# Rows of the MLP turned by DMA, one softmax normalisation per chunk, and two squares later in the prefix

**Trace summary.** One profiled execution on the slowest core, in us unless ns is written; L12 is line 12 of the kernel. 1 busy time (PEld: TensorE's weight loads), 2 busy tenths in 40 slices (PEclk: granted clock), 3 DMA queues, 4 the chain that ended last, 5 costly groups with the idle time before them and its releaser, 6 DMA issues.

```text
span 2140.5 us, 50451 instructions; the slowest of 8 cores (2130.3 to 2140.5 us)
## 1 busy us (share of the span) xinstructions
PE 2068.8 (97%) x17456; PEld 1476.5 (69%) x17456; DVE 857.8 (40%) x1640; ACT 751.5 (35%) x1900; POOL 757.7 (35%) x1200
## 2 busy tenths in 40 slices
PE   6979999999999899999999999999999999999998
PEld 3437777777777687787788766666666666666664
DVE  4856777877777333333333311111111111111110
ACT  4525555555554222222222322233323333222221
POOL 4202333333233222223222444444444444444432
PEclk9989999999999999999999999999999999999999
DMA  9944655555554867767875631111011111110000
GB/s 169 185 85 107 134 128 127 130 121 140 121 126 108 171 126 151 163 137 146 168 144 136 198 128 40 41 40 36 35 41 41 40 40 41 40 40 21 21 21 21
DMA packets 209718, 209.14 MB, mean 98 GB/s; under 512 B 145984, under 2 KB 154944, under 8 KB 208448
## 3 DMA queue, kind: packets, MB, share of 16 engines
q1 hardware_dynamic: 184768, 164.49, 27.3%
q0 software_dynamic: 24128, 40.38, 14.0%
q10 hardware_dynamic: 576, 1.05, 0.2%
HBM read 157.89 MB, written 62.91 MB: 103 GB/s over the span
## 4 chain that ended last, share of the span: by engine, by line
PE 77%; DVE 7%; issue 5%; DMA 5%; POOL 4%; ACT 1%; SPq 1%; DVEq 0%; POOLq 0%; ACTq 0%
PE bank L1468 21%; PE bank L561 17%; PE bank L1451 15%; PE bank L569 9%; PE bank L1192 5%; PE bank L575 4%; POOL uT L1567 3%; DVE ret L932 2%; DMA xb<-xprev 2%; PE bank L672 2%; DVE PTs L915 1%; PE bank L372 1%; DMA xin<-xprev 1%; DMA wo<-w_out 1%; PE bank L362 1%
## 5 line engine op out<-in xcount | busy, mean ns | idle before, releaser
L1451 PE MATMUL bank<-cxT,wup 128*128 128x256 bf16 x4096 | 458.8, 273 | 6.4 <-ACT rr L1491 6.4
L1468 PE MATMUL bank<-wdn,uT 128*128 128x512 bf16 x2048 | 444.6, 379 | 0.0
L1451 PEld LDWEIGHTS bank<-cxT,wup 128*128 128x128 bf16 x4096 | 398.8, 98 | 60.2 <-issue 10.9
L1567 POOL TENSOR_TENSOR uT<-rr 128x256 bf16<-128x256 f32 x512 | 350.0, 692 | 103.2 <-ACT rr L1491 98.8
L1468 PEld LDWEIGHTS bank<-wdn,uT 128*128 128x128 bf16 x2048 | 200.3, 98 | 238.3
L1491 ACT ACTIVATE rr<-bank 128x256 f32<-128x256 f32 x512 | 196.1, 383 | 268.8 <-PE bank L1451 197.9
L1522 DVE SCALAR_TENSOR_TENSOR ctmp<-bank,dss,gpml 128x512 f32<-128x512 f32 x64 | 45.1, 746 | 540.8 <-POOL dss L1556 540.8
L575 PE MATMUL bank<-winA,xT 128*128 128x512 bf16 (+1 forms) x1288 | 251.4, 346 | 0.0
L561 PE MATMUL bank<-xTg,wg 128*128 128x256 bf16 x2048 | 236.3, 274 | 4.5 <-ACT sgr L1227 4.5
L561 PEld LDWEIGHTS bank<-xTg,wg 128*128 128x128 bf16 x2048 | 201.5, 98 | 31.8 <-issue 4.6
L569 PE MATMUL bank<-xT,winA 128*128 128x128 bf16 x3336 | 201.8, 219 | 0.0
(11 more groups left out here) (114 smaller groups left out, 2353.9 us busy)
## 6 DMA issues: line engine op xcount, KB each, us to landing
xin<-x SPq DMA_DIRECT2D x32, 512.0 KB, 5.1
xres<-x SPq DMA_DIRECT2D x32, 512.0 KB, 6.2
out<-xres SPq DMA_DIRECT2D x32, 512.0 KB, 4.0
cx<-out SPq DMA_DIRECT2D x16, 1024.0 KB, 5.1
out<-cx SPq DMA_DIRECT2D x32, 512.0 KB, 2.6
xb<-xprev POOLq DMA_DIRECT2D x16, 512.0 KB, 16.6
xT_s<-xT SPq DMA_DIRECT2D x32, 256.0 KB, 2.2
ret_s<-ret SPq DMA_DIRECT2D x32, 256.0 KB, 4.8
```

Source lines behind the costliest of these rows:

```text
L1451: ins = pe.matmul(bank[n % 3][:, 0:256], lhsT=wup[:, k, ft * 128:(ft + 1) * 128], rhs=cxT[g % 2][:, k, :], start=(k == 0), stop=(k == 7))
L1468: ins = pe.matmul(bank[4 + 2 * cc + ct][:], lhsT=uT[:, ff, cc * 128:(cc + 1) * 128], rhs=wdn[:, ff, ct * 512:(ct + 1) * 512], start=(ff == ...
L1567: pool.tensor_tensor(out=uT[:, ft, :], in0=rr[n % 2][:], in1=rr[n % 2][:], op=ALU.mult).then_inc(po_u, 1)
```

**Old kernel.**

| what | value |
|---|---|
| median of 3 runs | 2136.74 us (2136.26 to 2137.74) |
| profiled execution, its own time / span of its slowest core | 2142.08 us / 2140.5 us |
| spans of the 8 cores | 2130.3 to 2140.5 us |
| busy share of the span: PE, PEld, DVE, ACT, POOL | 97%, 69%, 40%, 35%, 35% |
| chain that ended last | PE 77%, DVE 7%, issue 5%, DMA 5%, POOL 4% |
| DMA transposes xT<-xs (128 x 1024 bf16), x33 | 3.3 us median from issue to landing |
| issue of the first xin load / of the last wvf load in the prefix | 104.80 us / 106.06 us |
| one step of the prefix on TensorE (transposes at 60.22 and 64.12) | 3.9 us |

**Computes.**

```python
def reference(x, ...):
    h = rmsnorm(x, pre_mix_norm)
    q_r, k_r, v_r, g_r, q_s, k_s, v_s, gate_r, gate_s = split(h @ w_in)
    ret = silu(g_r) * retention_chunkwise(q_r, k_r, v_r)      # state carried from chunk to chunk
    swa = swa_gqa_sinks(q_s, k_s, v_s, sinks)                 # window of 128 keys, softmax with a sink logit
    merged = sigmoid(gate_r) * (ret @ w_ret_out) + sigmoid(gate_s) * (swa @ w_swa_out)
    x = x + rmsnorm(merged @ w_out, post_mix_norm)
    h = rmsnorm(x, pre_mlp_norm)
    u = square(relu(h @ w_up))
    return x + rmsnorm(u @ w_down, post_mlp_norm)
```

**Modification.** The MLP's transposes of all chunks but the first two are taken from TensorE, with VectorE's copies out of PSUM, and issued by SyncE as DMA transposes into the same buffers. In the window attention the two head groups' denominators are added first, then one reciprocal takes all eight, then both multiplies follow; the next chunk's score matmuls wait for each group's multiply by itself. In the prefix ScalarE's squares of the first two xin tiles stand at steps 29 and 30 (26 and 27 before). Three semaphores of the prefix are merged into one with the same waits.

```diff
@@ pe_third
         for g in range(NG):
-            up(g, 0, 20)
-            if g + 1 < NG:
-                pe_prep(pe, 2 * g + 2)
-            up(g, 20, 25)
-            if g + 1 < NG:
-                pe_prep(pe, 2 * g + 3)
-            up(g, 25, 32)
+            up(g, 0, 32)
             down(g)
@@ up of pe_third
-            pe.wait_ge(ve_cxT, 2 * g + 2)
+            if g == 0:
+                pe.wait_ge(ve_cxT, 2)
+            else:
+                wait_cxT(pe, 2 * g + 1)
@@ dve_third
                 dve_prep(dve, 2 * g + 2)
                 dve_prep(dve, 2 * g + 3)
-                dve_prepT(dve, 2 * g + 2)
-                dve_prepT(dve, 2 * g + 3)
@@ sp_third
+        def rows(c):
+            g, cc = divmod(c, 2)
+            sp.wait_ge(ve_cxs, c + 1)
+            if g >= 2:
+                sp.wait_ge(pe_up, 32 * (g - 1))
+            if c >= 3:
+                wait_cxT(sp, c - 1)
+            sp.dma_start_transpose(out=cxT[g % 2][:, :, cc * 128:(cc + 1) * 128], in_=cxs[c % 2][:]
+                                   ).then_inc(ld_cxT[g % 2], 16)
...
                 sp_pair(sp, g + 3)
+            if g + 1 < NG:
+                rows(2 * g + 2)
+                rows(2 * g + 3)
             for cc in range(2):
@@ win_scores of pe_first
-                if c >= 1:
-                    pe.wait_ge(ve_sw, 2 * c)
-                else:
+                if c == 0:
...
             for g, q_, k_ in ((0, qA, kA), (1, qB, kB)):
+                if blk == 1 and c >= 1:
+                    pe.wait_ge(ve_sw, 2 * c + g - 1)
                 for r in range(4):
@@ win_norm of dve_first
             for g in range(2):
                 dve.wait_ge(pe_pv, 2 * c + g + 1)
-                dve.tensor_tensor(out=d4, in0=o[:, :, 64], in1=es[c % 2][:, 8 + g * 4:8 + (g + 1) * 4],
-                                  op=ALU.add).then_inc(ve_den, 1)
-                dve.wait_ge(ve_den, 2 * c + g + 1)
-                dve.reciprocal(out=r4, in_=d4).then_inc(ve_rec, 1)
-                dve.wait_ge(ve_rec, 2 * c + g + 1)
+                dve.tensor_tensor(out=d8[:, g * 4:(g + 1) * 4], in0=out[g][:, :, 64],
+                                  in1=es[c % 2][:, 8 + g * 4:8 + (g + 1) * 4], op=ALU.add).then_inc(ve_den, 1)
+            dve.wait_ge(ve_den, 2 * c + 2)
+            dve.reciprocal(out=r8, in_=d8).then_inc(ve_rec, 1)
+            dve.wait_ge(ve_rec, c + 1)
+            for g in range(2):
                 dve.tensor_tensor(out=swa[c % 2][:, g * 256:(g + 1) * 256].rearrange("p (r d) -> p r d", d=64),
...
@@ act_prefix
-            if i == 26 or i == 27:
-                act_squares(act, i - 27)
+            if i == 29 or i == 30:
+                act_squares(act, i - 30)
```

More of the change, by code:

```diff
@@ L276, in build @@
     po_init = sem("po_init")
-    ve_wk, ve_vmean, ve_wv, pe_ptr, ac_pxT, ac_pss, ve_pms, ve_pr2, ve_prd = [
-        sem(n) for n in ("ve_wk", "ve_vmean", "ve_wv", "pe_ptr", "ac_pxT", "ac_pss", "ve_pms", "ve_pr2", "ve_prd")]
+    ve_wk, ve_vmean, ve_wv, pe_ptr, ac_pxT, ac_pss, ve_pr = [
+        sem(n) for n in ("ve_wk", "ve_vmean", "ve_wv", "pe_ptr", "ac_pxT", "ac_pss", "ve_pr")]
     pe_pk, ve_pkd, pe_pn, ve_pn, ac_nb, pe_pS, ve_S0 = [
@@ L315, in build @@
     ld_cx = [sem("ld_cx%d" % i) for i in range(4)]
+    ld_cxT = [sem("ld_cxT%d" % i) for i in range(2)]
     st_out = [sem("st_out%d" % i) for i in range(4)]
@@ L329, in after_first, with wait_cxT @@
         e.wait_ge(po_sb, NT)
+    def wait_cxT(e, c):
+        g, cc = divmod(c, 2)
+        e.wait_ge(ld_cxT[g % 2], 32 * ((g + 1) // 2) - 16 + 16 * cc)
     def after_first_stores(e):
@@ L395, in act_prefix @@
             if i >= 4:
-                act.wait_ge(ve_prd, i - 3)
+                act.wait_ge(ve_pr, 3 * (i - 3))
             act.activation(out=junk[:], in_=xb[i // 2 % 8][:, i % 2, :], func=AF.Square,
@@ L423, in keys @@
             dve.tensor_scalar(out=ss[:, 1:2], in0=ss[:, 0:1], scalar1=1.0 / D, scalar2=EPS, op0=ALU.mult,
[L424 to L427, removed]
+                              op1=ALU.add).then_inc(ve_pr, 1)
+            dve.wait_ge(ve_pr, 3 * i + 1)
+            dve.reciprocal(out=ss[:, 2:3], in_=ss[:, 1:2]).then_inc(ve_pr, 1)
+            dve.wait_ge(ve_pr, 3 * i + 2)
             dve.tensor_scalar(out=ss[:, 4:8], in0=c_pd[:, 4 * i:4 * i + 4], scalar1=ss[:, 2:3], scalar2=None,
-                              op0=ALU.mult).then_inc(ve_prd, 1)
-            dve.wait_ge(ve_prd, i + 1)
+                              op0=ALU.mult).then_inc(ve_pr, 1)
+            dve.wait_ge(ve_pr, 3 * i + 3)
             dve.wait_ge(pe_pk, i + 1)
@@ L941, in win_norm @@
                 dve.wait_ge(ve_sw, 2 * (c - 1))
+            out = [bank[6 + g][:, 0:264].rearrange("p (r d) -> p r d", d=66) for g in range(2)]
+            d8 = den[c % 2][:, 0:8]
+            r8 = den[c % 2][:, 8:16]
             for g in range(2):
                 dve.wait_ge(pe_pv, 2 * c + g + 1)
-                o = bank[6 + g][:, 0:264].rearrange("p (r d) -> p r d", d=66)
-                d4 = den[c % 2][:, g * 4:(g + 1) * 4]
-                r4 = den[c % 2][:, 8 + g * 4:8 + (g + 1) * 4]
-                dve.tensor_tensor(out=d4, in0=o[:, :, 64], in1=es[c % 2][:, 8 + g * 4:8 + (g + 1) * 4],
-                                  op=ALU.add).then_inc(ve_den, 1)
-                dve.wait_ge(ve_den, 2 * c + g + 1)
-                dve.reciprocal(out=r4, in_=d4).then_inc(ve_rec, 1)
-                dve.wait_ge(ve_rec, 2 * c + g + 1)
+                dve.tensor_tensor(out=d8[:, g * 4:(g + 1) * 4], in0=out[g][:, :, 64],
[4 more added lines that the diff above has]
+            for g in range(2):
                 dve.tensor_tensor(out=swa[c % 2][:, g * 256:(g + 1) * 256].rearrange("p (r d) -> p r d", d=64),
-                                  in0=o[:, :, 0:64], in1=r4.unsqueeze(2).to_broadcast([128, 4, 64]), op=ALU.mult
+                                  in0=out[g][:, :, 0:64],
+                                  in1=r8[:, g * 4:(g + 1) * 4].unsqueeze(2).to_broadcast([128, 4, 64]), op=ALU.mult
                                   ).then_inc(ve_sw, 1)
@@ L1154, in pe_prep @@
         pe.wait_ge(ve_cxs, c + 1)
[L1155 to L1159, removed]
+        pe.wait_ge(ve_btmp, 2 * (NT - 3) + 2)
+        pe_transposes(pe, bankh[6 + c], cxs[c], pe_ctr)
     def pe_second(pe):
@@ L1213, in act_row_squares @@
             if c >= 2:
-                act.wait_ge(pe_ctr, c - 1)
+                if c < 4:
+                    act.wait_ge(pe_ctr, c - 1)
+                else:
+                    wait_cxT(act, c - 2)
                 act.wait_ge(ve_cxs, c - 1)
@@ L1254, in dve_prep @@
         dve.wait_ge(po_crs, c + 1)
-        if c >= 2:
+        if 2 <= c < 4:
             dve.wait_ge(pe_ctr, c - 1)
+        elif c >= 4:
+            wait_cxT(dve, c - 2)
         dve.scalar_tensor_tensor(out=cxs[c % 2][:], in0=cx[c // 2 % 4][:, c % 2, :], scalar=css[c % 4][:, 2:3], in1=gpl[:],
@@ L1260, in dve_prepT @@
     def dve_prepT(dve, c):
-        g, cc = divmod(c, 2)
         dve.wait_ge(pe_ctr, c + 1)
[L1263 to L1266, removed]
+        dve.tensor_copy(out=cxT[0][:, :, c * 128:(c + 1) * 128],
+                        in_=bankh[6 + c][:, 0:1024].rearrange("p (k t) -> p k t", k=8)).then_inc(ve_cxT, 1)
     def dve_second(dve):
```

**Outcome.** Run time went down by 1.5%.

The changed kernel takes 2107.23 us, the median of 4 runs (2103.78 to 2107.53); the kernel before takes 2136.5 us, also the median of 4 runs. The ratio is 0.9853 with a 95% interval of 0.984 to 0.9866. That is 29 us by the medians, 31 us by the ratio and 28.6 to 34.2 us by the interval: faster, and within 1 us of the predicted 2108 us. All ratios here compare fast executions only; in some executions of several kernels the cores of one die ran at a lower clock, and those are left out.

The account below looks back on a forecast made before the run. The prediction took TensorE, busy for 97% of the span, to bound all three places. MLP 13.5 us, softmax 9 us and prefix 6 us sum to 28.5 us saved, giving 2108 us, range 2100 to 2119.

Parts of the forecast that it names:

- MLP: MLP stage: DMA turns replace eight TensorE transposes per chunk, 0.45 us each for thirty chunks, gaining 13.5 us.
- the slower end that was named: MLP: turns sharing SyncE's queue land late, 15 groups wait 3 us each, 45 us lost, 2153 us; chance of slower 0.03.
- Softmax: Window attention: last multiply about 0.4 us earlier, first group's scores not waiting for second group's output; 9 us gained.
- 0.3 us per chunk: 9 us: Window attention: TensorE's 31 waits for the second group's normalised output, 9.3 us in all, are covered, gaining 9 us.
- Prefix: Prefix: later squares remove TensorE's 13.7 us hold by ScalarE, but VectorE's centring of the last wvf delays key chunk 27; 6 us gained.
- I take 6: Prefix: outer products start at 136.8 instead of 144.67 us, gaining 8 us, 5 if the clock falls again; 6 taken.

**Why the total was right and two of its three terms were not.**

The change made the kernel 29 us faster by the medians and 31 us by the ratio (0.9853, interval 0.984 to 0.9866), because it took two things from TensorE, which is busy for 97% of the span: the transposes of 30 MLP chunks, 13.5 us when done alone (ratio 0.9937), and a hole ahead of the window scores in 31 chunks, 15 us when closed alone (0.993, interval 11 to 19 us; the first stage fell by 12.6 us there and by 14.1 us in the whole change). The third part, ScalarE's squares three steps later in the prefix, is worth 1.3 us alone (0.9994, 0.9983 to 1.0005), which can't be told from none. The product of the three ratios is 0.9861, inside the interval of the whole: the parts add up.

**MLP: right.** The prediction took the start-to-start cost of eight transposes, 0.45 us, times 30 chunks, 13.5 us; the stretch from the first w_up to the end fell from 921.9 to 908.3 us. With this part alone it fell to 908.4. The turns landed in 3.4 us (median; 7.9 us the longest on the slowest core), and on that core the second of a pair was there at least 21 us before it was needed, in most pairs 35 to 38. So the slower end that was named, each pair waiting for late turns, did not come near. The Trainium skill (VectorE: DVE Perf Modes, Rules for kernel authors) advises TensorE for a 128x128 transpose where PSUM will do as its destination, and the crossbar DMA otherwise. The runs go the other way here: turning a chunk, eight such transposes, takes the DMA 3.4 us and TensorE 0.45, and yet 13.5 us are won, because in the MLP (1200 to 2090 us of the changed kernel) TensorE was busy for 99% and the DMA engines for 17%.

**Softmax: mechanism right, size too small.** The prediction said that the last multiply would end about 0.4 us earlier, and in one chunk of each kernel it did: 0.47 us after the start of the retention scores before, 0.03 us after. The term that was mis-sized is "0.3 us per chunk: 9 us", read from a row of waits of 9.3 us for 31 times. Such a row counts idle time from the modelled end of the matmul before. In that chunk the row says 0.23 us, while the start of the window scores moved from 0.62 to 0.23 us after the retention scores, 0.39 us. The missing 0.16 us is that group's modelled 0.39 us less the 0.23 us after which a next group can start. With it a chunk is worth 0.30 + 0.16 = 0.46 us, and 31 chunks 14.3 us. The start times of all chunks give 14.5 us per core, and the first stage fell by 12.6 to 14.1 us. The Trainium skill (Perfetto Trace Analysis, Tensor Engine Instruction) says that the profiler computes a matmul's end from its size and does not observe it; the trace agrees, since back-to-back groups of 0.39 us start 0.22 to 0.23 us apart. The prediction credited both the shorter VectorE sequence and the wait by group. With one wait for both groups put back the ratio was 0.9931 beside 0.993, so the sequence did it; by start times the wait by group is worth 1.5 us at most.

**Prefix: mechanism right, size too large.** The prediction said that the wait for ScalarE would turn into one for VectorE, whose centring of the last value-weight load stands ahead of a key chunk that TensorE needs. That is what the trace shows: on the slowest core VectorE stopped 3.2 us for the load, TensorE 2.7 us for VectorE, and the clock fell again behind it. The term that was mis-sized is "I take 6". It came from the start of one group of TensorE's matmuls, 144.67 us before and 136.8 us forecast, on the one core of one execution that waited longest, 13.7 us. Both late landings that it used, 24.9 us for the xin load and 26.2 us for the value weights, are the latest in the seven kernels' profiles, 8 cores each; the others took 14.5 to 22.0 and 18.4 to 23.7 us. In three other runs with the squares in their old place the wait for ScalarE was 4.4 to 10.6 us, 6.6 in the median of 24 cores; the new wait is 3.7 in the median of 16. So the prefix got about 2.8 us shorter in the median, and the time with the later squares alone 1.3 us. That the new wait is what held the gain back was shown by centring the last load two steps later as well: the prefix ended 5.5 us earlier than with the later squares alone, TensorE's granted clock from 100 to 160 us was 1.00 on all cores (0.91 to 0.97 with the later squares alone), and the two together made the kernel 7 us faster (0.9967, interval 0.9955 to 0.998).

So 13.5 + 9 + 6 = 28.5 us met 13.5 + 15.0 + 1.3 = 29.8 us: 6 us too little in one term and almost 5 too much in another. That the total came out is luck: the two errors nearly cancel, and the right total does not vouch for its terms. The comparison of two profiled executions would have hidden it as well, since it shows a prefix 7.9 us shorter, of which some 5 us are the spread between executions.

Left open: the time with the wait by group alone and the old VectorE sequence; the later centring without the later squares; and why the late loads land so differently.

**What to carry to other kernels.**

Price a hole on TensorE by start times against the same pair of groups without the hole, not by the idle column: for groups of four small matmuls the column missed a third of it. A wait that hangs on a late load needs its spread over cores and executions before it enters a sum, and after moving it look at what stands next in order behind the same loads on the other engines. Where TensorE is busy nearly throughout, as here, a transpose by DMA can pay if its result has time to land, even though it takes the DMA longer.

**What the runs showed of the hardware.**

After a wait of much the same length the clock fell on some cores and not on others. The stretches of the changed kernel on its slowest core (us, busy us of five engines with instructions, granted clock, DMA share, GB/s):

```profile
100.00:130.00 30.00, 27.70 (x176) 14.33 (x173) 22.34 (x49) 17.56 (x27) 3.67 (x9) 1.00 0.91 180
130.00:135.00 5.00, 4.61 (x14) 1.82 (x15) 4.22 (x12) 1.01 (x2) 0.16 (x1) 0.66 0.00 0
135.00:152.00 17.00, 16.54 (x84) 7.61 (x82) 13.51 (x24) 4.77 (x7) 0.00 (x0) 1.00 0.27 57
```

The mean of 0.66 from 130 to 135 us lies between the levels of 1.2 and 2.4 GHz (0.5 and 1), so both were granted there, after TensorE had stood from about 127.7 to 130.4; before and after, the clock was full. In the kernel before, 13.7 us of waiting were followed by 0.61 over 7 us. But on two other cores of the changed kernel's same execution waits for the same scaled keys of 2.91 and 2.96 us left the clock at 1.00, and the groups behind them at 1.89 us:

```profile
127.84 1.89 PE L378 MATMUL bank<-pkd,xb 128*128 128x512 bf16 x8 [2.91 <-DVE pkd L440]
129.56 1.89 PE L368 MATMUL bank<-wk,pxT 128*128 128x512 bf16 x8
```

So the length of the wait alone does not tell whether the clock falls.

The same load of 512 KB (wvf, the last of its kind) landed after 18.4 to 26.2 us in the seven kernels' profiles, 8 cores each, with no change to the load itself. That spread of 8 us is larger than what the later squares brought to the prefix, about 2.8 us.
